# Table operations on VectorE, two transposes on TensorE and one weight load of a decoder block are put elsewhere

## What was changed

Three things are moved. The eleven VectorE operations that build the distance tables go behind the scaling of the first transposed activations and the row norms. In attention, the turn of the last differential pair (g = 10) goes ahead of the output piece of that step, on TensorE, and its copy ahead of the next exponentials, on ScalarE; the turn of the last head's probabilities, and the product behind it, each go behind one more output piece. In the experts' part, the first row of `gu_ring` to be loaded again is loaded in one piece of 1 MB after the row's last matmul, no longer in two halves after the first and the second half of its matmuls.

```diff
-EXTRA = 4
+EXTRA = 3
...
-            gu_part(2, 0, 0, 1, 1)
-            gu_part(2, 0, 1, 1, 2)
-            for k in range(1, 6):
-                gu_part(2, k, 0, 2, k + 2)
-            sp.wait_ge(gu_used, 8)
+            def gu_part(e, k, value):
+                sp.wait_ge(gu_used, value)
+                sp.dma_start(gu_ring[:, k, :], gu_v[:, e, k // 2, WS * (k % 2):WS * (k % 2 + 1)]).then_inc(gu_in[k // 2], 16)
+
+            for k in range(6):
+                gu_part(2, k, k + 1)
+            sp.wait_ge(gu_used, 7)
             load_gu(2, 0, 3)
...
                 if g in PAIR_AT:
                     keep_mixT(PAIR_AT[g])
+                if g in TURN_AT and g > NH:
+                    keep_mixT(TURN_AT[g])
                 if g + 1 < 2 * NH:
                     exps(g + 1)
...
-                if g in TURN_AT:
+                if g in TURN_AT and g <= NH:
                     keep_mixT(TURN_AT[g])
...
-                for i, (kt, a) in enumerate(OUT.get(g, ())):
+                if g in TURN_AT and g > NH:
+                    turn_mix(TURN_AT[g], g)
+                for kt, a in OUT.get(g, ()):
                     out_project(kt, a)
-                    if i == 0 and g in TURN_AT and g >= NH + 1:
-                        turn_mix(TURN_AT[g], g)
...
+            out_project(6, 0)
             turn_probs(2 * NH - 1)
-            out_project(6, 0)
+            out_project(2, 1)
             pv_pair(2 * NH - 2)
-            out_project(2, 1)
             out_project(3, 1)
             out_project(7, 0)
...
                         last = times_gate_up(k, b, 0, 2)
-                        if k == 0 and b == 0:
-                            last.then_inc(gu_used, 1)
...
-                return {0: 32, 1: 16, 2: 16}.get(s, 0)
+                return 16 * (s < 3)
...
-            link(V.tensor_scalar(mod_int, dist_int, 3, None, ALU.bitwise_and))
-            link(V.tensor_scalar(dist_dil, mod_int, 0.0, None, ALU.is_equal))
...
-            link(V.tensor_scalar(scores[1][:, 0, :], dist_diff, 0.0, FAR, ALU.is_lt, ALU.mult))
-            link(V.tensor_tensor(dist_diff, dist_diff, scores[1][:, 0, :], ALU.max))
             mean_square(1, sq_done, 1)
             for a in range(TT):
                 last = V.tensor_scalar(diag[:, a, :], ident[:, :], st[:, 2 + a:3 + a], None, ALU.mult)
             last.then_inc(diag_ready, 1)
+            link(V.tensor_scalar(mod_int, dist_int, 3, None, ALU.bitwise_and))
+            link(V.tensor_scalar(dist_dil, mod_int, 0.0, None, ALU.is_equal))
...
+            link(V.tensor_scalar(scores[1][:, 0, :], dist_diff, 0.0, FAR, ALU.is_lt, ALU.mult))
+            link(V.tensor_tensor(dist_diff, dist_diff, scores[1][:, 0, :], ALU.max))
```

More of the change, by code:

```diff
@@ L311, in dn @@
                 load_dn(e, q, n % 3)
-            def gu_part(e, k, b, n, value):
-                c0 = WS * (k % 2) + FF * b
+            def gu_part(e, k, value):
                 sp.wait_ge(gu_used, value)
-                sp.dma_start(gu_ring[:, k, FF * b:FF * (b + n)], gu_v[:, e, k // 2, c0:c0 + FF * n])\
-                    .then_inc(gu_in[k // 2], 16)
-            gu_part(2, 0, 0, 1, 1)
-            gu_part(2, 0, 1, 1, 2)
-            for k in range(1, 6):
-                gu_part(2, k, 0, 2, k + 2)
-            sp.wait_ge(gu_used, 8)
+                sp.dma_start(gu_ring[:, k, :], gu_v[:, e, k // 2, WS * (k % 2):WS * (k % 2 + 1)]).then_inc(gu_in[k // 2], 16)
+            for k in range(6):
+                gu_part(2, k, k + 1)
+            sp.wait_ge(gu_used, 7)
             load_gu(2, 0, 3)
@@ L1134, in _ @@
             last.then_inc(diag_ready, 1)
+            link(V.tensor_scalar(mod_int, dist_int, 3, None, ALU.bitwise_and))
+            link(V.tensor_scalar(dist_dil, mod_int, 0.0, None, ALU.is_equal))
+            link(V.scalar_tensor_tensor(out=mult, in0=dist_diff, scalar=128.0, in1=dist_dil, op0=ALU.is_le, op1=ALU.add))
+            link(V.tensor_scalar(mod_int, dist_int, 15, None, ALU.bitwise_and))
+            link(V.tensor_scalar(dist_dil, mod_int, 0.0, None, ALU.is_equal))
+            link(V.tensor_tensor(mult, mult, dist_dil, ALU.add))
+            link(V.scalar_tensor_tensor(out=mult, in0=dist_diff, scalar=0.0, in1=mult, op0=ALU.is_ge, op1=ALU.mult))
+            link(V.tensor_scalar(dist_dil, mult, 0.0, FAR, ALU.is_equal, ALU.mult))
+            link(V.tensor_tensor(dist_dil, dist_dil, dist_diff, ALU.max))
+            link(V.tensor_scalar(scores[1][:, 0, :], dist_diff, 0.0, FAR, ALU.is_lt, ALU.mult))
+            link(V.tensor_tensor(dist_diff, dist_diff, scores[1][:, 0, :], ALU.max))
             def keep_qk(t0, b, scale):
```

## What the kernel has to compute

```python
h = rms_norm(x, attn_norm_w[l])
proj = h @ w_in[l]
dq, dk, dv, lq, lk, lv = jnp.split(proj, split_at, axis=-1)
...
o_diff = diff_attention(dq, dk, dv, diff_slopes, lam)        # causal, ALiBi, A1 - lam*A2
o_diff = rms_norm(o_diff, diff_subln_w[l]) * (1.0 - lam_init)
...
o_dil = dilated_attention(lq, lk, lv, dil_slopes)            # windows 128, 512, 2048; dilations 1, 4, 16
mix = jnp.concatenate([o_diff..., o_dil...], axis=-1)
x = x + mix @ w_out[l]
x = x + moe_ffn(rms_norm(x, ffn_norm_w[l]), router_w[l], router_b[l],
                w_gate_up[l], b_gate_up[l], w_down[l], b_down[l])
return rms_norm(x, final_norm_w)
```

## Where the time went without the edit

| what | value |
|---|---|
| median of 3 runs | 1069.0 us (1068.5 to 1069.12) |
| the profiled execution's own time | 1068.95 us |
| its span | 1067.2 us |
| PE (TensorE matmul) busy | 1014.3 us, 95% |
| DVE (VectorE) busy | 228.9 us, 21% |
| ACT (ScalarE) busy | 115.6 us, 11% |
| POOL (GpSimd) busy | 21.7 us, 2% |
| queue q1, share of the 16 DMA engines' span | 94.5% |
| HBM over the span | 397 GB/s |
| chain that ended last, by engine | PE 57%, DMA 32%, DVE 6% |

### Profiler output for the unedited kernel

The page is one execution under the profiler, slowest core; times in us unless marked ns, Lnnn a source line. Parts: engine busy times, 40 slices in busy tenths (PEclk is TensorE's granted clock), DMA queues, the critical chain, the costliest instruction groups (busy, mean ns, idle before and its releaser), DMA issues.

```text
span 1067.2 us, 12150 instructions
## 1 busy us (share of the span) xinstructions
PE 1014.3 (95%) x4953; PEld 431.2 (40%) x4953; DVE 228.9 (21%) x511; ACT 115.6 (11%) x271; POOL 21.7 (2%) x39
## 2 busy tenths in 40 slices
PE   8999999999999999999998989898998989898996
PEld 7686543434343434343433324242433333242432
DVE  3576542111111111111111111121211111111111
ACT  1133411000000000000000000000000000000001
POOL 1001310000000000000000000000000000000000
PEclk9999999999999999999999999999999999999999
DMA  9935579999999999999999999999999999999996
GB/s 304 409 132 238 192 301 364 427 427 428 428 427 429 426 428 429 427 428 426 428 427 429 428 429 429 428 428 429 428 429 429 428 429 428 429 428 429 428 422 257
DMA packets 37405, 423.90 MB, mean 397 GB/s; under 512 B 6192, under 2 KB 6208, under 8 KB 12064
## 3 DMA queue, kind: packets, MB, share of 16 engines
q1 hardware_dynamic: 35328, 422.80, 94.5%
q10 hardware_dynamic: 2048, 0.67, 0.2%
HBM read 422.41 MB, written 1.05 MB: 397 GB/s over the span
## 4 chain that ended last, share of the span: by engine, by line
PE 57%; DMA 32%; DVE 6%; SPq 2%; issue 1%; ACT 1%; POOL 0%; DVEq 0%
DMA gu_ring<-in_w_gate_up_dram 32%; PE psum L950 21%; PE psum L1000 15%; PE psum L912 5%; PE psum L672 5%; PE psum L647 3%; PE psum L677 2%; PE psum L787 2%; DVE mixed L1410 2%; DVE mixed L1406 1%; DVE mixed L1408 1%; SPq L271 1%; PE psum L719 0%; PE psum L936 0%; ACT mixed L587 0%
## 5 line engine op out<-in xcount | busy, mean ns | idle before, releaser
L950 PE MATMUL psum<-gu_ring,mixed 128*64 128x512 f32 x2048 | 453.6, 595 | 34.3 <-DMA gu_ring<-in_w_gate_up_dram 34.3
L950 PEld LDWEIGHTS psum<-gu_ring,mixed 128*64 128x64 f32 x2048 | 140.8, 137 | 325.0 <-issue 252.8
L1000 PE MATMUL psum<-dn_ring,mixed 128*64 128x512 f32 x928 | 206.0, 595 | 3.2 <-ACT mixed L587 2.6
L1000 PEld LDWEIGHTS psum<-dn_ring,mixed 128*64 128x64 f32 x928 | 64.9, 137 | 127.3 <-issue 122.5
L1406 DVE TENSOR_SCALAR mixed<-psum 128x512 f32<-128x512 f32 x32 | 22.1, 692 | 426.3 <-PE psum L950 426.3
L1363 DVE TENSOR_TENSOR mixed<-posm,iota 128x256 f32<-128x256 f32 x47 | 20.0, 425 | 243.3 <-PE psum L647 243.0
L605 ACT ACTIVATE mixed<-psum 128x512 f32<-128x512 f32 x30 | 17.9, 597 | 448.4 <-PE psum L950 448.4
L931 PE MATMUL psum<-mixed 64*128 64x512 f32 x256 | 63.6, 615 | 0.7 <-ACT mixed L591 0.7
L672 PE MATMUL psum<-gu_ring 128*128 128x256 f32 x256 | 57.5, 381 | 1.8 <-ACT gu_ring L491 1.8
L912 PE MATMUL psum<-mixed,xres 128*128 128x128 f32 x480 | 59.0, 281 | 0.0
L912 PEld LDWEIGHTS psum<-mixed,xres 128*128 128x128 f32 x480 | 57.9, 197 | 0.0
(11 more groups left out here) (153 smaller groups left out, 395.2 us busy)
## 6 DMA issues: line engine op xcount, KB each, us to landing
gu_ring<-in_w_gate_up_dram SPq DMA_DIRECT2D x123, 2048.0 KB, 28.3
dn_ring<-in_w_down_dram SPq DMA_DIRECT2D x55, 2048.0 KB, 20.1
mixed<-in_w_down_dram SPq DMA_DIRECT2D x6, 2048.0 KB, 13.1
gu_ring<-in_w_in_dram SPq DMA_DIRECT2D x11, 1024.0 KB, 17.3
gu_ring<-in_w_gate_up_dram SPq DMA_DIRECT2D x8, 1024.0 KB, 8.4
dn_ring<-in_w_down_dram SPq DMA_DIRECT2D x5, 1024.0 KB, 20.9
dn_ring<-in_w_out_dram SPq DMA_DIRECT2D x4, 1024.0 KB, 9.4
gu_ring<-in_w_gate_up_dram SPq DMA_DIRECT2D x4, 512.0 KB, 21.3
```

The costliest lines, as they stand in the source:

```text
L950: last = mm(bank[b0 + b][CAP * c:CAP * (c + 1), :], xg[:, k, CAP * half:CAP * (half + 1)], gu_ring[:, 8 * half + k, w0:w0 + 512], start=Fa ...
L1000: last = mm(bank[4][CAP * c:CAP * (c + 1), :], actT[:, a0:a0 + CAP], dn_slot[slot][:, k // 2 % 2, w0:w0 + 512], start=False, stop=(k == KT ...
```

## Expected

The prediction took the expert-weight stream, not an engine, to bound the kernel's end. Its terms, 0.2 + 1.0 + 0.8 - 0.3 = 1.7 us off 1069.0, gave 1067.3 us; it forecast 1067.2 us, range 1065.9 to 1068.5.

## Measured

The kernel needs nearly the same time, 0.3% less.

| | before | after |
|---|---|---|
| median | 1069.01 us (11 runs, 1068.5 to 1071.13) | 1066.34 us (11 runs, 1065.29 to 1067.03) |
| span of the profiled execution | 1067.2 us | 1064.6 us |
| PE busy | 1014.3 us | 1013.9 us |
| HBM over the span | 397 GB/s | 398 GB/s |

The ratio is 0.997, 95% interval 0.9963 to 0.9978: the kernel is faster, by 2.67 us (0.25%) between the medians. The time lies inside the range given, 0.86 us under the forecast of 1067.2 us; the case that was held to be the likeliest, a change within 0.2%, did not come.

A forecast was written before the change was run, and what follows sets the result against it.

The forecast's parts named there:

- the case that was held to be the likeliest: Whole kernel: time changes by no more than 0.2%, chance 0.56, against 0.40 for faster and 0.04 for slower.
- That the stream of weights carries an early gain to the end: Experts: time saved on TensorE before the weight stream's last gap, a little after 161 us, reaches the end.
- That moving the tables brings 0.2 us at the start: Start: VectorE's copy of prm comes earlier, but the first w_in load lands at 7.73 us, leaving 0.2 us.
- That the last differential pair's turn brings 1.0 us: Attention: the first dilated pair's 1.22 us wait for ScalarE's copy nearly goes; 1.0 us counted as gain.
- That the last head's turn, behind one more output piece, brings 0.8 us: Attention: an output piece fills the 0.77 us wait for GpSimd before that turn; gain 0.8 us.
- That loading the first returned row in one piece costs 0.3 us: Experts: refill starts about 0.9 us later, a longer load may win part back; estimated cost 0.3 us.

## Afterwards

### Why the prediction was wrong about the likeliest case and right about most of the sum

The main cause of the 2.67 us is the two moved turns of attention: with them alone the kernel took 1066.81 us, 2.18 us less than the kernel before among executions with an undisturbed clock, and TensorE came to the experts 2.16 us earlier (156.19 in place of 158.35 us). One load of 1 MB, issued after the first row's last matmul, in place of two halves issued earlier brought some 0.5 us more; the tables brought nothing. The two effects add up: 2.18 + 0.46 = 2.64 us, and the whole change measured 2.65 us among such executions. That they meet so closely is luck, as the medians are not known to 0.01 us.

The prediction added up 0.2 us for the tables, 1.0 and 0.8 us for the two turns and a cost of 0.3 us for the load to 1.7 us, which gives 1067.3 us; the 1067.2 us that it then forecast has no term for the last 0.1 us.

**That the stream of weights carries an early gain to the end: right.** The prediction held that from 200 to 1000 us the stream sets the time (428 GB/s, DMA share 1.01, before and after), so whatever is won ahead of its last gap at about 161 us arrives. The chain of waits, followed back from the last instruction, shows it: the first wait for weights came 2.19 us earlier (538.61 to 536.42 us), and the last one, at the end, 2.52 us (1006.77 to 1004.25 us). The Trainium skill, "DMA: Bandwidth & Descriptors", section "Where 436 GB/s comes from", puts the ceiling of the SBUF side at 435 GB/s and says that between HBM and SBUF the HBM side binds, at about 358 GB/s for a core; it also names a measurement of 425 GB/s, near the first figure. By 358 GB/s, these 800 us would take 956 us (428 / 358 times 800, an estimate from that page's figure). With this one core at work the trace has 428 GB/s over them, and the measurement decides: it agrees with 435 GB/s as a ceiling and not with a limit of 358 GB/s.

**That moving the tables brings 0.2 us at the start: right that most of the wait stays, and the gain was 0.** The table operations held VectorE's copy of prm, the factors that scale the first activations, until 7.20 us, though what it copies was there by about 5.6 us, and it looked like 1.6 us. The first weights land at 7.73 us, and the prediction therefore allowed 0.2 us. The copy now begins at 5.40 us, the first projection at 7.99 us in place of 7.94 us, and the wait is put down to the load. The tables moved alone gave a ratio of 1.0001 (0.9991 to 1.001). A wait that the profile named ScalarE was one of two that ended within 0.2 us of each other.

**That the last differential pair's turn brings 1.0 us: right.** The turn ahead of the output piece removed the wait of 1.22 us for ScalarE's copy. The first dilated pair's product began 1.15 us earlier (118.71 to 117.56 us), and with this turn alone the first gather came 1.16 us earlier and the kernel took 1.17 us less. The wait for GpSimd before the last head's turn did not grow by it: it stayed at 0.77 us. That the other engines' chains start from scores that also came earlier fits this, but no run isolates it.

**That the last head's turn, behind one more output piece, brings 0.8 us: right, a little small.** The wait for GpSimd ahead of it was 0.77 us; with it moved as well, the first gather came 1.00 us earlier than with the pair's turn alone (156.19 in place of 157.19 us). The wait was counted from the modelled end of the last matmul, and groups that follow each other without a wait begin ahead of that end: after the change the turn starts at 134.42 us, while the 3.60 us of the group before it, begun at 130.98 us, would end at 134.58 us. These 0.16 us are most of the missing 0.23 us.

**That loading the first returned row in one piece costs 0.3 us: wrong, and this is the step that failed.** The prediction reasoned that one piece is issued 0.9 us later relative to TensorE, so the stream restarts later, and that a longer load wins back only a part. The stream does restart later: the first window of 2 us after the queue runs dry moves at 82 GB/s. But the early halves had not given what their issue promised: before, the stream moved at 195, 262 and 199 GB/s between 162 and 168 us, with DMA shares of 0.74, 0.90 and 0.96; after, in the same places of TensorE's work, it moved at 82, 319 and 348 GB/s, which is more in sum (749 against 656, each over 2 us: 0.19 MB). With the one piece alone the kernel took 0.46 us less (1068.53 against 1068.99 us; ratio over all executions 0.999, 0.9981 to 0.9999). The low rates of 162 to 168 us could have been read before the change: a load issued early is worth only the bytes that it moves early. That the one piece would move faster, they could not tell.

With the load turned from a cost of 0.3 us into a gain of 0.46 us, the turns at 2.16 instead of 1.8 us and the tables at 0, the sum of 1.7 us becomes 2.6 us. Of the missing 0.9 us the load is 0.76 us. The change is then 0.25%, on the other side of the 0.2% (2.1 us) at which the prediction's cases part. The 56% for "within 0.2%" rested on a sum that lay 0.4 us from that line, with a term whose sign was an estimate. That the time still fell inside the range owes more to the width of the range than to this term.

What was slow is the early issue by the traces, not the size of the halves. In the profiled executions, the three kernels without an early half (one piece twice, and two halves both issued after the row's last matmul) took 908.4, 908.4 and 908.6 us from the first gather to the end; the four with the first row in early halves took 908.7 to 909.1 us, and the one with four rows so took 909.9 us. The bytes moved up to 52 us behind the gather part in the same way, 27,966 to 27,984 KB without an early half and 27,636 to 27,824 KB with one. The median over all executions did not show it for the late halves (ratio 0.9999, 0.999 to 1.0008), where the clock fell near the start in 4 of 11. Each of these figures is one execution, and the late halves were issued one right behind the other, the early ones about 0.9 us apart, so the spacing is not parted from the moment. Why the stream is slow behind an early half stays open.

### What to carry to other kernels

Where a prefetched stream sets the end, find its last gap: TensorE's waits ahead of it counted in full here, though TensorE is busy 95% of the time, and a wait there goes if the work that the waiting copy needs is moved ahead of independent filler. Before a wait is booked as gain, look at when the second input of the same instruction lands. And when a transfer is split to start it earlier, compare the GB/s in the windows behind the issue, not the times of issue.

### What the runs showed of the hardware

The clock of TensorE falls in some executions near the start, though the program is the same. In the profiled execution of the kernel that changes only the first row's load, TensorE's first work (from 1.13 us on) and its first transposes ran at the full clock; it then stood idle for 1.65 us before the first projection at 7.94 us. The windows of this kernel from there on (the third column from the right is the granted clock):

```profile
6.00:8.00 2.00, 0.35 (x4) 0.12 (x2) 1.86 (x5) 0.59 (x2) 0.00 (x0) 1.00 1.03 393
8.00:9.00 1.00, 1.00 (x3) 0.83 (x4) 0.10 (x1) 1.00 (x2) 0.00 (x0) 0.54 0.99 397
9.00:10.00 1.00, 1.00 (x4) 0.82 (x3) 0.00 (x0) 1.00 (x3) 0.00 (x0) 0.50 1.02 422
10.00:11.00 1.00, 1.00 (x4) 0.73 (x4) 0.00 (x0) 0.32 (x2) 0.00 (x0) 0.50 1.03 418
11.00:12.00 1.00, 1.00 (x5) 0.86 (x4) 0.00 (x0) 0.00 (x0) 0.00 (x0) 0.75 1.02 414
```

For some 3 us the clock is at half, 1.2 GHz in place of 2.4 GHz. The 32 matmuls of the first projection group took 8.86 us where before they took 7.17 us, and the first gather came at 160.02 us in place of 158.35 us. The end shows it too: of 30 executions of the kernel before, 9 had a mean clock of 0.997 and a median of 1070.46 us, the other 21 a median of 1068.99 us. This 1.5 us is three times what the changed load brings, so a median over few executions can hide such a term or invent it. The profiled executions of before and after both kept the full clock there, with idle times of about the same length (1.75 and 2.00 us), so the idle time alone does not decide it. The Trainium skill, "TensorE: Matmul & The Clock Gate", section "What's actually happening", says that the clock has two levels only; the windows agree, with 0.50 and 1.00 in the full ones and mixtures (0.54, 0.75) where the change falls inside a window.
